# From pick 512 on, the weight ring's three places as six more row buffers

**Profiler page.** One profiled execution on the slowest core, in us unless ns is written; L12 is line 12 of the kernel. 1 busy time (PEld: TensorE's weight loads), 2 busy tenths in 40 slices (PEclk: granted clock), 3 DMA queues, 4 the chain that ended last, 5 costly groups with the idle time before them and its releaser, 6 DMA issues.

```text
span 2677.2 us, 24118 instructions
## 1 busy us (share of the span) xinstructions
PE 2167.1 (81%) x7331; PEld 1124.3 (42%) x7331; DVE 1556.7 (58%) x3943; ACT 668.8 (25%) x1667; POOL 1728.6 (65%) x1585
## 2 busy tenths in 40 slices
PE   6859999977788787787877799998877877777776
PEld 4646655633344333343432465555433433222222
DVE  0146566665657775544464656667576788554444
ACT  1223254132211121213231323532222121111111
POOL 1125666557676766786777566566667776777775
PEclk9779999989999999998999899999989999999999
DMA  9979999999999999999999799899989999999998
GB/s 315 303 236 352 385 339 320 342 327 376 346 395 393 394 390 385 372 397 348 382 383 378 295 387 388 298 331 332 345 312 360 358 369 333 366 387 408 409 408 312
DMA packets 359636, 954.02 MB, mean 356 GB/s; under 512 B 29249, under 2 KB 159573, under 8 KB 359381
## 3 DMA queue, kind: packets, MB, share of 16 engines
q0 software_dynamic: 222976, 810.02, 80.3%
q1 hardware_dynamic: 99348, 98.60, 11.1%
q10 hardware_dynamic: 37184, 43.86, 4.8%
HBM read 950.00 MB, written 2.36 MB: 356 GB/s over the span
## 4 chain that ended last, share of the span: by engine, by line
PE 33%; DMA 22%; POOL 21%; DVE 13%; issue 9%; ACT 2%; SPq 0%; DVEq 0%; ACTq 0%
PE ps L1406 17%; POOL v_rows L495 11%; POOL u_rows L488 10%; DMA v_rows<-in_peer_v_dram,idx 10%; DMA u_rows<-in_peer_u_dram,idx 10%; DVE u_rows L1072 5%; PE ps L1176 5%; PE ps L1225 3%; PE ps L1357 2%; PE ps L1220 1%; PE ps L1155 1%; DMA ring<-in_w_ada_dram 1%; DMA v_rows<-in_w_ada_dram 1%; ACT diag L790 1%; PE ps L1329 1%
## 5 line engine op out<-in xcount | busy, mean ns | idle before, releaser
L1406 PE MATMUL ps<-v_rows,diag 128*128 128x512 f32 x3072 | 1512.1, 626 | 399.7 <-DMA v_rows<-in_peer_v_dram,idx 227.9
L1072 DVE CUSTOM_DVE_ANT_0 u_rows<-u_rows,h 128x1024 f32<-128x1024 f32 x768 | 940.7, 1227 | 899.8 <-DMA u_rows<-in_peer_u_dram,idx 893.0
L495 POOL DMA_INDIRECT v_rows<-in_peer_v_dram,idx x768 | 840.4, 1094 | 483.4 <-PE ps L1406 317.8
L488 POOL DMA_INDIRECT u_rows<-in_peer_u_dram,idx x768 | 864.8, 1126 | 374.6 <-issue 227.3
L1406 PEld LDWEIGHTS ps<-v_rows,diag 128*128 128x128 f32 x3072 | 563.7, 197 | 1179.3 <-issue 918.1
L790 ACT ACTIVATE diag<-ident,weight 128x128 f32<-128x128 f32 x768 | 245.3, 390 | 516.1 <-DVE weight L1080 516.1
L784 ACT ACTIVATE gelu<-dots 128x4 f32<-128x4 f32 x192 | 39.4, 205 | 881.1 <-DVE dots L1072 878.7
L1176 PE MATMUL ps<-hT,q_tile 128*128 128x128 f32 (+1 forms) x1024 | 180.5, 330 | 0.0
L1176 PEld LDWEIGHTS ps<-hT,q_tile 128*128 128x128 f32 x1024 | 160.6, 194 | 34.9 <-issue 22.7
L1225 PE MATMUL ps<-ring,hT 128*128 128x256 f32 x416 | 96.0, 385 | 4.0 <-ACTq L590 4.0
L784 ACT ACT_TABLE_LOAD x71 | 91.1, 1283 | 31.2 <-DVE dots L1072 24.2
(11 more groups left out here) (190 smaller groups left out, 1491.9 us busy)
## 6 DMA issues: line engine op xcount, KB each, us to landing
ring<-in_w_ada_dram SPq DMA_DIRECT2D x38, 1024.0 KB, 16.5
q_tile<-in_peer_wq_dram ACTq DMA_DIRECT2D x32, 1024.0 KB, 12.6
ring<-in_w_in_dram SPq DMA_DIRECT2D x23, 1024.0 KB, 17.1
ring<-in_w_out_dram SPq DMA_DIRECT2D x15, 1024.0 KB, 14.6
u_rows<-in_peer_u_dram,idx POOLq DMA_INDIRECT x768, 6.6
v_rows<-in_peer_v_dram,idx POOLq DMA_INDIRECT x768, 6.6
u_rows<-in_w_ada_dram SPq DMA_DIRECT2D x5, 1024.0 KB, 17.6
v_rows<-in_w_ada_dram SPq DMA_DIRECT2D x5, 1024.0 KB, 12.0
```

The costliest lines, as they stand in the source:

```text
L488: nc.gpsimd.indirect_dma_start(u_rows[:, n % SLOTS, :], None, table_u, bass.IndirectOffsetOnAxis(idx[:, turn % NB, k:k + 1], 0)).then_inc( ...
L495: nc.gpsimd.indirect_dma_start(v_rows[:, n % SLOTS, :], None, table_v, bass.IndirectOffsetOnAxis(idx[:, turn % NB, k:k + 1], 0)).then_inc( ...
L1072: V.tensor_tensor_reduce(out=u_rows[:, n % SLOTS, :], in0=u_rows[:, n % SLOTS, :], in1=h2[:, turn % NB, :], scale=1.0, scalar=0.0, op0=ALU ...
L1406: ins_ = M.matmul(ps_y[:, half * 512:(half + 1) * 512], diag[:, n % DIAGS, :], v_rows[:, n % SLOTS, half * 512:(half + 1) * 512], start=(n ...
```

**Starting point.**

- median of three runs: 2681.5 us
- span of the profiled execution, beside its three runs' 2679.1 to 2687.37 us: 2677.2 us
- PE, DVE, ACT, POOL busy: 81%, 58%, 25%, 65%
- share of the queue of the gathers of 16 DMA engines: 80.3% (810.02 MB)
- HBM traffic over the span: 356 GB/s
- a gather, from issue to landing (median): 6.6 us
- chain that ended last, by engine: PE 33%, DMA 22%, POOL 21%, DVE 13%, issue 9%, ACT 2%

**Computes.**

```python
def peer(h, wq, k1, k2, u, v):
    q = (x @ wq).reshape(T, PEER_HEADS, 2, PEER_KEY_DIM // 2)
    s1 = jnp.einsum('thd,nd->thn', q[:, :, 0], k1).astype(jnp.float32)
    s2 = jnp.einsum('thd,nd->thn', q[:, :, 1], k2).astype(jnp.float32)
    ...  # the 16 best pairs of keys of every head: idx, and softmax of their scores: g
    def one_chunk(args):
        xc, ic, gc = args
        a = jnp.einsum('td,tkd->tk', xc, u[ic])
        return jnp.einsum('tk,tkd->td', gc * jax.nn.gelu(a, approximate=False), v[ic])
```

**Change tried.** From pick 512 on (`WIDE`), the rows go round seven places of u and seven of v in place of four each. The three more of each kind are the ring's places, split in two: the first half for u, the second for v. Picks 512 to 515 go to the old four places; picks 516 to 518 are the first in the ring. Before the first of them POOL waits for the last output projection. The order in which POOL issues is as before.

```diff
--- before.py
+++ after.py
@@ -161,6 +161,29 @@
 def landings(n):
 
     return n // DEEP + 1 if n < SHALLOW else SHALLOW // DEEP + (n - SHALLOW) // RING + 1
+
+
+WIDE = BASE[3]
+WIDER = SLOTS + RING
+
+
+def row_slot(n):
+
+    return n % SLOTS if n < WIDE else (n - WIDE) % WIDER
+
+
+def row_before(n):
+
+    if n < WIDE + SLOTS:
+        return n - SLOTS
+    return n - WIDER if n >= WIDE + WIDER else -1
+
+
+def row_landings(n):
+
+    if n < WIDE:
+        return n // SLOTS + 1
+    return (n - WIDE) // WIDER + 1 + (WIDE // SLOTS if row_slot(n) < SLOTS else 0)
 
 
 class Steps:
@@ -375,8 +398,8 @@
         gexp_in = sem("gexp_in")
         gexp_out = sem("gexp_out")
         idx_ready = [sem(f"idx_ready{i}") for i in range(2)]
-        u_landed = [sem(f"u_landed{i}") for i in range(SLOTS)]
-        v_landed = [sem(f"v_landed{i}") for i in range(SLOTS)]
+        u_landed = [sem(f"u_landed{i}") for i in range(WIDER)]
+        v_landed = [sem(f"v_landed{i}") for i in range(WIDER)]
         u_free = sem("u_free")
         v_free = sem("v_free")
         gelu_ready = sem("gelu_ready")
@@ -399,6 +422,14 @@
             rows = (u_rows, v_rows)[(i - RING) // 2]
             a = 2 * ((i - RING) % 2)
             return rows[:, a:a + 2, :].rearrange("p a (b n) -> p (a b) n", n=WT)
+
+        def row(rows, n):
+
+            i = row_slot(n)
+            if i < SLOTS:
+                return rows[:, i, :]
+            half = 4 * (rows is v_rows)
+            return ring[:, i - SLOTS, half:half + 4, :].rearrange("p k n -> p (k n)")
 
         block = ctx.enter_context(nc.Block())
 
@@ -483,17 +514,19 @@
                 turn, k = n // PICKS, n % PICKS
                 if k % TOPK == 0:
                     pool.wait_ge(idx_ready[turn % 2], turn // 2 * HEADS + k // TOPK + 1)
-                if n >= SLOTS:
-                    pool.wait_ge(u_free, n - SLOTS + 1)
-                nc.gpsimd.indirect_dma_start(u_rows[:, n % SLOTS, :], None, table_u,
-                                             bass.IndirectOffsetOnAxis(idx[:, turn % NB, k:k + 1], 0)).then_inc(u_landed[n % SLOTS], 16)
+                if row_before(n) >= 0:
+                    pool.wait_ge(u_free, row_before(n) + 1)
+                if n == WIDE + SLOTS:
+                    pool.wait_ge(mo_ready, outs_before(len(STAGES)))
+                nc.gpsimd.indirect_dma_start(row(u_rows, n), None, table_u,
+                                             bass.IndirectOffsetOnAxis(idx[:, turn % NB, k:k + 1], 0)).then_inc(u_landed[row_slot(n)], 16)
 
             def gather_v(n):
                 turn, k = n // PICKS, n % PICKS
-                if n >= SLOTS:
-                    pool.wait_ge(v_free, n - SLOTS + 1)
-                nc.gpsimd.indirect_dma_start(v_rows[:, n % SLOTS, :], None, table_v,
-                                             bass.IndirectOffsetOnAxis(idx[:, turn % NB, k:k + 1], 0)).then_inc(v_landed[n % SLOTS], 16)
+                if row_before(n) >= 0:
+                    pool.wait_ge(v_free, row_before(n) + 1)
+                nc.gpsimd.indirect_dma_start(row(v_rows, n), None, table_v,
+                                             bass.IndirectOffsetOnAxis(idx[:, turn % NB, k:k + 1], 0)).then_inc(v_landed[row_slot(n)], 16)
 
             for n in range(TOTAL + SLOTS):
                 if n < TOTAL:
@@ -1068,8 +1101,8 @@
             def dot(n):
                 turn = n // PICKS
                 g = n // GROUP
-                dve.wait_ge(u_landed[n % SLOTS], 16 * (n // SLOTS + 1))
-                V.tensor_tensor_reduce(out=u_rows[:, n % SLOTS, :], in0=u_rows[:, n % SLOTS, :], in1=h2[:, turn % NB, :], scale=1.0,
+                dve.wait_ge(u_landed[row_slot(n)], 16 * row_landings(n))
+                V.tensor_tensor_reduce(out=row(u_rows, n), in0=row(u_rows, n), in1=h2[:, turn % NB, :], scale=1.0,
                                        scalar=0.0, op0=ALU.mult, op1=ALU.add,
                                        accum_out=dots[:, g % 2, n % GROUP:n % GROUP + 1]).then_inc(u_free, 1)
 
@@ -1401,10 +1434,10 @@
                 if n % PICKS == 0 and turn > 0:
                     pe.wait_ge(y_free, turn)
                 pe.wait_ge(diag_ready, n + 1)
-                pe.wait_ge(v_landed[n % SLOTS], 16 * (n // SLOTS + 1))
+                pe.wait_ge(v_landed[row_slot(n)], 16 * row_landings(n))
                 for half in range(2):
                     ins_ = M.matmul(ps_y[:, half * 512:(half + 1) * 512], diag[:, n % DIAGS, :],
-                                    v_rows[:, n % SLOTS, half * 512:(half + 1) * 512], start=(n % PICKS == 0), stop=True,
+                                    row(v_rows, n)[:, half * 512:(half + 1) * 512], start=(n % PICKS == 0), stop=True,
                                     skip_group_check=True)
                 ins_.then_inc(v_free, 1)
```

**Effect.** Run time went down by 1.2%.

The changed kernel takes 2651.27 us (median of four runs, 2646.51 to 2663.32) against 2684.43 us for the kernel before (four runs): a ratio of 0.9881 with a 95% interval of 0.9854 to 0.9909, or about 33 us less (24 to 39). The profiled executions, from which all rows come, have spans of 2648.5 us and 2677.2 us, 28.7 us apart.

What follows compares the result with a forecast made beforehand. POOL's issuing of gathers was taken to set the end: removable waits of 32 us at most, capped at 17 us by the DMA engines, part perhaps lost to index waits; 14 us off 2681.5 gave 2668 us (2654 to 2684).

Steps and rivals of the forecast that it cites:

- The main cause: From 2000 to 2350 us, three more places of each kind should take nearly all POOL's waits, which lie on its path.
- The size: the step that failed: From 2000 to 2350 us, raising the DMA share from 0.97 to 1.02 gives back 17 us; 14 us was taken.
- The waits: 32 us at most: From 2000 to 2350 us, POOL waits 25.4 us for TensorE to free v and 6.6 us for dots to free u.
- Outside of the stretch: From 2350 us on, POOL never waits for a buffer, at 2.59 us a pair, so more buffers can't help.
- Index waits: Waits for a new head's indices stay; POOL reaches them earlier, so part of the gain may turn into those; no size given.
- The gathers' own length: Gathers from 2000 to 2350 us take 1.12 us each on POOL, against 0.99 later; the change leaves this alone.
- The way to a loss: Saturated DMA: later landings, delayed query weights, drain a few us longer; ends near 2688 us; slower by over 0.3%: chance 0.09.

**Why the prediction was half right: the cause held, the cap on it did not.**

The forecast was 2668 us (2654 to 2684), faster; the time was 2651.3 us, 33 us less instead of 14.

**The main cause, as forecast.** The forecast said that three more places of each kind take away POOL's waits for places, and that these waits lie on the path that sets the end. They do: POOL issues all gathers in one fixed order, one u and one v in turn, and from pick 512 on that issuing sets the pace. With four places of each kind POOL had to wait whenever VectorE, busy with an index search, was late with the dot products and so held up the weights and TensorE too. With seven places these waits are gone: between pick 528 and 656 POOL's idle time fell from 101.9 to 78.1 us while its busy time stayed (286.07 and 286.90 us), and the stretch shrank from 388.2 to 364.9 us. One more place of each kind instead of three already gave about 30 us (2656.35 us). Waits of 2.4 us at most, less than a pair's time, let one expect that, but only half of it came so: in that kernel POOL's idle time in the stretch fell by 12 us, and its gathers were 11 us shorter by luck of their timing, as told below. That more transfers in flight did it, of whichever kind, is ruled out by seven places of u alone, which gave nothing (2682.08 us).

**The size: the step that failed.** The prediction held that the DMA engines were nearly full and capped the gain with "The DMA engines allow less: raising their share from 0.97 to 1.02 over 350 us gives back 17 us", and took 14 us. The gain was 33 us, and 23.3 us in this stretch alone. The DMA share, busy time of the DMA engines, is not a measure of what is left. With the change the same stretch moved 379 GB/s at a share of 0.99 instead of 357 at 0.97: 6% more bytes a second for 2% more share. With the dot products halved it moved 401 GB/s at 1.02. Going the other way, a quarter of the gathers' bytes taken away lowered the share only to 0.85, while the rate fell to 283 GB/s. A busy DMA engine is not a full one. The bytes for each second showed the room in the profile before: 358 against 405 GB/s in the last stretch, 13%, which over 350 us is 41 us (an estimate), more than all of POOL's waits. A limit of the DMA engines exists, but further off: no kernel here held more than 409 to 410 GB/s, and with the dots halved the stretch came near it.

**The waits: 32 us at most.** That sum was right by luck. The forecast took the totals of two rows of waits (25.4 us for TensorE and 6.6 us for the dot products, 42 times) as removable, but 0.3 us of each is the gap that stands before any gather, 13 us together; 19 us were real. A few more hid in the rows put down to "issue" (longest 3.7 us where the others are 0.3), and the whole of the stretch up to pick 656 gave 23.3 us.

**Outside of the stretch.** The forecast counted from 2000 us on. The first picks after the change, 508 to 528, gave another 4.4 us. That no gain was to be had once POOL has no wait to lose held: from pick 656 to 767, 286.8 us before, 285.5 after.

**Index waits.** Waits for the indices of a new head were to take back a part. POOL's one long wait for new indices grew from 12.3 to 14.2 us, so they took 1.9 us.

**The gathers' own length.** The forecast said that the change leaves it alone. That held (286.07 and 286.90 us of busy time), but the prediction had no reason for it, and with other numbers of places it was 8 to 11 us less. It is the dot products that stretch a gather which begins while one runs: with them halved a gather took 0.98 us instead of 1.12, and the kernel 2633.43 us.

**The way to a loss.** Later landings, a later query tile and a longer drain all came, but small: the gathers' median landing went from 6.2 us to between 6.5 and 6.8 us up to pick 656 and from 6.6 to 7.9 us after it, that of the query tile from 15.8 to 16.4 us, and from the last u gather to the end it took 1.2 us longer.

**Which of the places do it.** This was not in the prediction. Seven places of u with four of v gave nothing (2682.08 us, ratio 1.0, 0.9973 to 1.0027); seven of v with four of u gave 19 us (ratio 0.993). Neither does what both do, and of those 19 us some 11 are shorter gathers. One late engine holds both rings, and POOL, which takes them in turn, stops at whichever runs out first: with only u widened the waits for v grew from 27.9 to 39.8 us, with only v widened those for dot products from 6.6 to 25.6 us. POOL's busy time between pick 528 and 656 was 275 to 278 us in the kernels with five places or with only one kind widened, and 286 to 287 us before and with the change, one profiled execution each. The difference lies in the gathers that dot products stretch: what they take above 0.94 us adds up to 35 to 38 us in those three and to 46 and 47 us in the other two. What stays open is why the gathers begin at better times there.

**What to carry to other kernels.**

Where one engine issues into two rings of buffers in turn, count its real waits (total less the usual gap for each) and deepen both rings: widening a single one moved the wait to the other here. Ask by how much the slowest burst exceeds the ring, since one place more may be enough. For the room that the DMA engines have, compare GB/s with the best stretch of the same kind of transfer, not their busy share. And split a gain into the issuing engine's idle and busy time before calling it one of waits.

**What the runs showed of the hardware that was not expected.**

A gather issued by POOL takes 0.94 us, but one that begins while VectorE's dot product (1.23 us, both inputs in the on-chip memory) runs ends 0.81 us after the dot does, and so takes up to 2.0 us. A gather that began before the dot is not stretched. With the dots halved the mean fell from 1.12 to 0.98 us between pick 528 and 656.

At the very start of a dot it is the other way round. From pick 528 on, 8 gathers of the kernel after the change began less than 0.04 us after a dot did. All 8 took 0.94 to 0.96 us, and their dots took 1.29 us instead of 1.23. The same holds for 4 gathers in the kernel before, of which this is one from the timeline above, with POOL's line beside it:

```profile
2115.21 1.29 DVE L1072 CUSTOM_DVE_ANT_0 u_rows<-u_rows,h 128x1024 f32<-128x1024 f32 x1
2115.25 0.94 POOL L495 DMA_INDIRECT v_rows<-in_peer_v_dram,idx  x1 [0.30 <-issue]
```

A gather that is well under way holds up no dot: the 196 dots that began 0.1 to 0.9 us into a gather took 1.22 to 1.23 us.

The dot product is not the only operation of VectorE that does this. In the kernel before, 33 gathers began well inside a product of two tensors of the index search (`same<-same,best_f`, 128x512), at least 0.15 us before its end. They took 1.14 us on average, and their median ended 0.81 us after it, as with the dots. Another 33 began in the same way inside a FIND_INDEX8 of that search (`pos<-top,cand`) and took 0.94 us, as if nothing ran.

The Trainium skill, in "SBUF — State Buffer", section "SBUF: two separate sides", says that VectorE and GpSimd share a port pair that is held for a whole instruction, also by a VectorE operation with two SBUF inputs against a GpSimd operation that reads SBUF, and that the loser blocks fully. The traces agree for the dot product: the gathers end at a fixed time after it, 0.81 us. They don't agree for the gather, which holds up a dot by 0.07 us at its start and not for its 0.94 us. No run here shows that this port is the cause.

Because of this, moving less made the kernel slower. With a quarter of the gathers' bytes taken away from the change, the gathers alone (from pick 656 to 767) took 326.2 us instead of 285.5, since more gathers fell into the middle of dots: those that began in one took 1.38 us instead of 1.02. With full-sized gathers, at an even 2.57 us a pair, 104 of 111 began only 1.0 to 1.1 us into the dot.

The highest rate held over a long stretch by these gathers was 409 GB/s (2350 to 2600 us after the change), at a DMA share of 1.03; with the dots halved it was 410 GB/s from 2316 to 2590 us.
